# A hybrid decoder layer on eight cores: another engine issues the decay-row DMAs, and two products come later in the order

### What is the reference?

```
proj = rms_norm(x, norm_g) @ w_in
z, xbc, dt_raw, u, z_pool, g_a, g_b = split(proj)
xbc = silu(causal_conv4(xbc));  x_ssm, B, C = split(xbc);  dt = softplus(dt_raw + dt_bias)
# SSD in chunks of 128; a_cs = cumsum(dt * a_neg) in the chunk
m = (C @ B.T) * exp(mask(a_cs[l] - a_cs[s]))            # the decay rows are a_cs along the free axis
y_a = m @ (x_ssm*dt) + (C @ state) * exp(a_cs) + x_ssm*d_skip
y_a = group_rms_norm(y_a * silu(z), gnorm_g)             # 4 groups of 512
pooled = trailing_mean(u, windows 2/4/8/16) - u          # 4 groups of 256
y_b = (pooled @ pool_mix_w[group] + pool_mix_b) * pool_scale * silu(z_pool)
merged = sigmoid(g_a) * (y_a @ w_branch_a) + sigmoid(g_b) * (y_b @ w_branch_b)
x = x + merged @ w_out
x = x + sigmoid(rms_norm(x, ple_norm_g) @ w_ple_gate) * (p @ w_ple_up)
out = rms_norm(x, final_g)                               # x is 2048 x 1024, f32
```

### What does the change do?

SyncE issues the decay-row DMAs (stage "rows") in its own order, with the same waits. Their place in the list for groups 0 and 1 is later, as are the subtraction (seg) and exponential (seg_exp) of group 0. The mixing product of groups 0 to 2 comes after tile 0 of the next group instead of after tile B, that of the last group after ga 1 instead of gb 0; the transposes of y of groups 0 to 2 come after tile 2 instead of tile 1.

```diff
--- before.py
+++ after.py
@@ -143,13 +143,14 @@
     for g in range(GROUPS):
         tile = {t: ("project", LAST, g, t) for t in ("B", "C") + X_TILES}
         if g == 0:
-            put(tile["B"], ("rows", 0), ("rows", 1))
-            put(tile["C"], ("seg", 0, 0))
-            put(tile[1], ("seg", 0, 1))
-            put(tile[2], *[("seg_exp", 0, c) for c in range(OC)])
+            put(tile[3], ("rows", 0))
+            put(("z", 0, 1), ("rows", 1))
+            put(tile[1], ("seg", 0, 0))
+            put(tile[2], ("seg", 0, 1))
+            put(tile[3], *[("seg_exp", 0, c) for c in range(OC)])
         else:
-            put(tile["B"], ("mix", g - 1))
-            put(tile[1], ("y_tr", g - 1))
+            put(tile[0], ("mix", g - 1))
+            put(tile[2], ("y_tr", g - 1))
         if g + 1 < GROUPS:
             if g:
                 put(tile["C"], ("rows", g + 1))
@@ -165,7 +166,7 @@
         put(("zp", g, 1), ("y", g, 1))
         put(("u", g, 0), ("y_root", g))
         put(("u", g, 1), ("y_scale", g))
-    put(("gb", 0), ("mix", last))
+    put(("ga", 1), ("mix", last))
     put(("a", last, 3), ("merge", 0))
     for j in range(1, KT):
         put(("wb", j), ("merge", j))
@@ -644,6 +645,17 @@
                         k = c * KT // NC
                         some = slice(k, k + KT // NC)
                         sp.dma_start(xch[:, some], x_channels[b - 1, :, some]).then_inc(x_in[c].sem, 16)
+                elif kind == "rows":
+
+                    g, = args
+                    if g == 0:
+                        sp.wait_ge(acs_out, 16)
+                    if g >= 2:
+                        sp.wait_ge(y_diag_psum.sem, y_diag_psum.at(g - 2, OC - 1))
+                    for c in range(OC):
+                        src = acs_dram[g * HG:(g + 1) * HG, chunk(c)]
+                        sp.dma_start(m[g % 2][:, c], src.partition_broadcast(P))\
+                            .then_inc(rows_in[g % 2].sem, 16)
                 elif kind == "x2_load":
 
                     sp.wait_ge(unit_done.sem, unit_done.at("a", GROUPS - 1, 0))
@@ -857,16 +869,6 @@
                                    bank[BANK[stage]][:, 0:OC * P], ACT.Copy).then_inc(cbs_full.sem, 1)
 
 
-                elif kind == "rows":
-                    g, = args
-                    if g == 0:
-                        act.wait_ge(acs_out, 16)
-                    if g >= 2:
-                        act.wait_ge(y_diag_psum.sem, y_diag_psum.at(g - 2, OC - 1))
-                    for c in range(OC):
-                        src = acs_dram[g * HG:(g + 1) * HG, chunk(c)]
-                        act.dma_start(m[g % 2][:, c], src.partition_broadcast(P))\
-                            .then_inc(rows_in[g % 2].sem, 16)
                 elif kind == "seg_exp":
                     g, c = args
                     act.wait_ge(seg_full.sem, seg_full.at(g, c))
```

### Where does the old version spend its time?

How to read it: one execution, slowest core, us unless ns; L and a number is a source line. 1 busy time by engine, 2 the same in 40 slices (tenths; PEclk the granted TensorE clock), 3 DMA queues, 4 the chain that set the end, 5 groups by cost and what they waited for, 6 DMA issues and landing times.

```text
span 911.0 us, 13226 instructions; the slowest of 8 cores (904.7 to 911.0 us)
## 1 busy us (share of the span) xinstructions
PE 863.5 (95%) x4732; PEld 738.1 (81%) x4732; DVE 653.1 (72%) x1074; ACT 514.1 (56%) x771; POOL 627.1 (69%) x758
## 2 busy tenths in 40 slices
PE   5899999999999999999799799989989998999994
PEld 3678888888888888888688789978888988999883
DVE  4769989879979879979598768668856834422127
ACT  6576656765656765556465464545456445454473
POOL 2547864647854657845457759857876977899994
PEclk9999999999999999999999899999999999999998
DMA  8532325522234622212623253543442344665551
GB/s 262 180 103 70 92 75 157 171 84 72 91 88 143 184 71 88 81 64 70 181 86 116 93 151 116 151 125 116 154 135 85 116 139 139 204 224 172 183 178 47
DMA packets 39377, 115.21 MB, mean 126 GB/s; under 512 B 3568, under 2 KB 12176, under 8 KB 39312
## 3 DMA queue, kind: packets, MB, share of 16 engines
q1 hardware_dynamic: 28640, 102.79, 36.2%
q10 hardware_dynamic: 10672, 11.57, 4.7%
HBM read 113.27 MB, written 1.08 MB: 126 GB/s over the span
## 4 chain that ended last, share of the span: by engine, by line
PE 81%; DVE 5%; ACT 3%; POOL 3%; issue 3%; DMA 2%; ACTq 1%; SPq 0%; DVEq 0%
PE bank L1370 24%; PE bank L1372 23%; PE bank L1371 23%; PE bank L1509 4%; POOL w_lo L690 3%; PE bank L1570 1%; PE bank L1543 1%; DMA xin<-in_x 1%; DVE sg L1343 1%; ACTq L868 1%; DMA xrows<-in_x 1%; PE bank L1463 1%; PE bank L1464 1%; PE bank L1561 1%; ACT w_hi L735 1%
## 5 line engine op out<-in xcount | busy, mean ns | idle before, releaser
L690 POOL TENSOR_TENSOR w_lo<-w_raw,w_hi 128x256 fp32r<-128x256 f32 x696 | 578.9, 865 | 241.4 <-ACT w_hi L735 241.0
L1370 PE MATMUL bank<-h_hi,w_hi 128*128 128x512 f32 (+2 forms) x920 | 337.6, 367 | 2.8 <-ACT ubuf L912 0.8
L1372 PE MATMUL bank<-h_hi,w_lo 128*128 128x512 f32 (+2 forms) x920 | 329.5, 358 | 0.0
L1371 PE MATMUL bank<-h_lo,w_hi 128*128 128x512 f32 (+2 forms) x920 | 329.0, 358 | 0.0
L735 ACT ACTIVATE w_hi<-w_raw 128x1024 fp32r<-128x1024 f32 x174 | 183.1, 1055 | 76.2 <-DMA w_raw<-in_units 61.9
L1370 PEld LDWEIGHTS bank<-h_hi,w_hi 128*128 128x128 f32 x920 | 174.9, 190 | 27.9 <-issue 1.6
L1372 PEld LDWEIGHTS bank<-h_hi,w_lo 128*128 128x128 f32 x920 | 174.4, 190 | 26.0
L1371 PEld LDWEIGHTS bank<-h_lo,w_hi 128*128 128x128 f32 x920 | 174.9, 190 | 22.6
L1130 DVE SCALAR_TENSOR_TENSOR conv_out<-cbuf,par,conv_out 128x512 f32<-128x512 f32 x160 | 140.9, 881 | 38.0 <-ACT conv_out L824 31.8
L830 ACT ACTIVATE conv_out<-conv_out,par 128x512 f32<-128x512 f32 x80 | 57.8, 723 | 108.4 <-DVE conv_out L1134 108.0
L1134 DVE SCALAR_TENSOR_TENSOR conv_out<-cbuf,par,conv_out 128x512 f32<-128x512 f32 x80 | 86.5, 1081 | 0.7
(11 more groups left out here) (234 smaller groups left out, 1234.4 us busy)
## 6 DMA issues: line engine op xcount, KB each, us to landing
w_raw<-in_units SPq DMA_DIRECT2D x174, 512.0 KB, 3.8
xch<-in_x_channels SPq DMA_DIRECT2D x12, 512.0 KB, 8.8
xrows<-in_x ACTq DMA_DIRECT2D x12, 512.0 KB, 5.4
m<-acs_scratch ACTq DMA_DIRECT2D x8, 512.0 KB, 9.3
xin<-in_x SPq DMA_DIRECT2D x4, 512.0 KB, 7.4
mx_raw<-in_w_mix ACTq DMA_DIRECT2D x4, 256.0 KB, 4.0
x<-in_x SPq DMA_DIRECT2D x1, 1024.0 KB, 8.0
out<-y_out SPq DMA_DIRECT2D x2, 512.0 KB, 2.9
```

The costliest lines, as they stand in the source:

```text
L690: last = pool.tensor_tensor(w_lo[s][:, part], w_raw[s][:, part], w_hi[s][:, part].bitcast(F32), ALU.subtract)
L1370: pe.matmul(dst, lh, rh, start=start, stop=False)
L1371: pe.matmul(dst, lh, rl, start=False, stop=False)
L1372: return pe.matmul(dst, ll, rh, start=False, stop=stop)
```

### How fast was the old version?

| | |
|---|---|
| time, median of 3 runs | 912.39 us (912.23 to 913.96) |
| profiled execution: its own time / span of the slowest core | 912.78 us / 911.0 us |
| TensorE matmul busy | 863.5 us, 95% |
| VectorE / ScalarE / GpSimd busy | 653.1 / 514.1 / 627.1 us |
| chain that ended last: PE / DVE / ACT / POOL / issue | 81 / 5 / 3 / 3 / 3% |
| granted TensorE clock by core | 0.984 to 0.989 |

### Faster or slower?

Run time went down by 0.67%.

The changed kernel takes 906.76 us (905.57 to 907.38, 6 runs) against 912.69 us of the kernel before on the same chips; the ratio is 0.9933 (95% interval 0.992 to 0.9947), so 6.1 us are gained where 19.5 were forecast. The profiled execution took 907.05 us, its slowest core 905.3 us (core 1).

The account below looks back on a forecast made before the run. TensorE, busy nearly without a gap, was taken to bound the last block. Gains of 5.7 + 10.8 + 4.5 less 1.5 gave 19.5 us, so 893 us was predicted, range 889 to 899.

Parts of the forecast that it names:

- The waits before the mixing products: Operand pl_lo comes late; with the product two tiles later, waits of 4.39, 3.59 and 2.81 us vanish: 10.8 us gained.
- The last mixing product: Fourth wait, 1.4 us, just before a stretch busy with GpSimd's weight splitting: half gained, half perhaps lost again, counted 0.
- The decay rows: At the transposes of B: with SyncE issuing, ScalarE goes on, TensorE's 4.77 us wait goes; gain about 5.7 us.
- The clock: TensorE's low clock behind the mixing-product waits goes with them, about 4.5 us; behind the decay-row wait, about 0.9 us.
- The transposes of y: One tile later, they put 1.66 us of VectorE work ahead of the weighted x: 1.5 us lost in three groups.
- The strongest way to the other side: Row DMAs hold SyncE's weight loads, starving TensorE; late y parts stall each next branch product: 914 us, slower 0.02.

### Why was the prediction wrong: a second wait stood behind the first?

The forecast was 893 us (889 to 899), a gain of 19.5 us; measured were 906.76 us against 912.69, a gain of 6.1 us. The direction held. The sum had five terms.

**The waits before the mixing products (forecast 10.8 us back): the step that failed, and the main cause.** It was argued that the product's operand comes late, that two tiles of matmuls cover the lateness, and so the waits of 4.39, 3.59 and 2.81 us vanish. The operand did come late and the product no longer waits. But the VectorE pooling that makes it stands, in the order of both ScalarE and VectorE, ahead of the next group's tile B. ScalarE idled 3.66 us for it before it could copy B out of its bank, and TensorE's tile 0 needs that bank. The wait came back at tile 0: 2.85 us for the first group, 7.7 us in all three on core 6, so only about 3 of 10.8 us were real there; in the mean of the eight cores 6.6 of 10.2 us came back. In the kernel before, the same wait had run unseen beneath the longer one: ScalarE's copies of B began at 518.56 us, 0.3 us after the late product. With the pooling moved behind B's convolution on both engines, and nothing else changed, the three waits were gone, 3.8 us remained at the products, and the kernel took 902.5 us instead of 906.8. With only ScalarE's part of it moved behind the copies of B, the wait moved on to the transposes of B (2.59 us), which VectorE's convolution of B holds back, and the kernel took 909.6 us. So it is the pooling's place on both engines, not the queue of one. ScalarE idled its 3.66 us with the copies of B next but one in its order and did not take them first, though TensorE had ended B early in that time. The Trainium skill, in "TensorE: Matmul & The Clock Gate", section "Architectural detail: the array is 16× 32×32, not 1× 128×128", calls ScalarE's and VectorE's queues strict FIFO. The trace agrees with it.

**The last mixing product (forecast 0).** Half of its 1.4 us wait was to be gained and half lost. Its move cost about 3 us: with this product alone put back, the kernel took 904.1 us. The product had filled a wait for ScalarE's sigmoid of the first gate. Without it TensorE idled 3.58 us at once, where it had idled 1.44 and 0.47 us around 1.7 us of useful work. Behind the longer wait the clock fell to half on all eight cores, for 3.8 us in the mean; with the product put back it fell there on none. The forecast had no term for either.

**The decay rows (forecast 5.7 us).** The mechanism was right and the size too large: with the decay rows' part of the change alone the kernel took 909.9 us, ratio 0.996, about 3.7 us gained (2.3 to 5.1 by the interval). ScalarE had been held 8.65 us and TensorE 4.77 on core 6; both are gone, and TensorE's start on the first group's C by B product came 4.7 us earlier in the mean of the cores. The term was read from core 6 alone, where TensorE's wait was one of the longest: by core it was 1.8 to 5.0 us, 3.6 in the mean. It also overlooked that the exponentials of the first group move: with a table load on either side (1.28 us each) they now hold up a SiLU, for 1.1 to 1.2 us of TensorE on every core. The Trainium skill, in "Trainium Kernel Development and Optimization", section "Key Constraints", says that issuing DMAs from several engines saves only the sequencers' time, as all run on the same 16 DMA engines. The time at stake here was of that kind: four issues took 8.65 us on ScalarE, while SyncE's two pairs took 1.01 and 1.06 us. The change gave these DMAs to another engine and also spread them into two pairs; which of the two won the time was not run apart.

**The clock (forecast 4.5 us with the waits, 0.9 with the rows).** The right mechanism, and most of the size. In the mean of the cores, from 300 to 880 us, TensorE had half clock for 15.8 us before and for 7.3 us after, and was busy for 14.5 and 6.9 us of it, so at half speed 7.2 against 3.4 us were lost: 3.8 us gained where 5.4 were forecast. That is more than the waits gave: all of TensorE's waits from 430 to 870 us came to 18.5 us before and 15.8 us after in the mean of the cores, 2.8 us less, where 15.6 less were forecast. Most waits moved or shrank, and behind the shrunken ones the clock often stayed up. Where a wait of 2.85 us remained it could still come down (0.75 over 511 to 517 us on core 6).

**The transposes of y (forecast a loss of 1.5 us).** The wait that was forecast came, but not by them. The state products (TensorE's update of the scan's state) waited 2.1 us for the weighted x in the mean of the cores, where no core had waited over 0.2 us before. With the transposes alone put back one tile earlier these waits were 3.1 us, and the kernel took 908.8 us, about 1.9 us more (ratio 0.9954, 0.9939 to 0.997, against 0.9933, 0.992 to 0.9947: the intervals just overlap). With the mixing products back as well they were gone on every core. So the mixing product's new place brought them, and the transposes' own later place eased them. Why is not shown: the forecast took its VectorE slack from a trace in which the mixing product's VectorE work stood two tiles earlier, and my reading is that leaving the transposes next to that work would have crowded both.

The strongest way to the other side, SyncE's weight loads starving TensorE, did not occur. ScalarE's idle time ahead of weight DMAs grew over the whole execution from 61.9 to 69.6 us on core 6, but TensorE did not see it: its waits for GpSimd's weight parts were 2.4 us in total before and 1.8 us after on that core.

### What carries over to other kernels?

When a product waits for an operand, look at what else is queued behind that operand's producer on each engine before crediting a later place with the whole wait: the next reader of the same in-order engine, and the bank that it must free, give the second wait, and only the difference of the two ends is won. Postponing a consumer also takes it away from a gap that it may have been filling; if the next instruction waits for something else, the gap grows by the consumer's own length. What helped more here was to move the producer behind the work that the next tiles needed first, which left 3.8 us of waits at the product instead of 7.7 us at tile 0. That and the last product's old place were not tried together. And waits are worth reading on all cores: core 6 alone shows 6.0 us of waits gone, the mean of the eight 2.8.

### What did the runs show of the hardware that was not expected?

The issue of a DMA is not a fixed cost of the engine. ScalarE's four decay-row DMAs, issued back to back, took 0.40, 0.60, 3.57 and 3.98 us in the kernel before (core 6); SyncE's, in pairs with a weight load between, took at most 0.585:

```profile
L657 SPq DMA_DIRECT2D m<-acs_scratch x8: 390/509/585, 440.7 to 576.7; - x8
...
DMA to landing us min/median/max: 6.1/7.8/9.2
```

(The columns of the first line are minimum, median and longest issue in ns, then the first and last start in us; core 6 of the changed kernel.) The engine is not what makes the difference: ScalarE's own pair for the third group, in the kernel before, is as short as SyncE's.

```profile
525.20 0.37 ACTq L868 DMA_DIRECT2D m<-acs_scratch  x1
...
525.60 0.60 ACTq L868 DMA_DIRECT2D m<-acs_scratch  x1
```

It was the third and fourth issue right behind the first two that took long. SyncE's weight load right behind its first pair took 1.93 us too, the next one 0.35. Whether two spaced pairs on ScalarE would have gained as much as the change was not run.

The same wait does not always bring the clock down. In the profiled execution of the changed kernel the first wait at tile 0 is 2.83 to 2.85 us on all eight cores; the clock fell to half around its end on cores 0, 1, 2 and 6 and stayed up on the other four. In the kernel before, the third wait at a mixing product was of the same length (2.6 to 2.9 us), and the clock fell on all eight. So the wait's length alone does not tell whether the clock falls. The spans of the changed kernel's cores run from 898.8 to 905.3 us and their mean granted clocks from 0.986 to 0.995.
